# The order of the experts behind the fixed four, turned by seven places

## The chip, the cores and the metric

The kernel runs on one core of a Trainium2 chip. The metric is the time of one execution on the device in microseconds (us); the median of several executions is compared. Before the change it is 3153.19 us (three runs, 3151.4 to 3155.55).

## The reference

512 tokens of width 1024 go through two blocks of two layers each. The change touches the two expert layers (one in each layer of the second block), whose reference is, cut to what matters:

```python
def hier_moe(x, rg_w, rg_b, re_w, re_b, w_gu, w_down):
    g_p, g_idx = lax.top_k(softmax(t @ rg_w + rg_b), 1)          # one of 4 groups
    e_p, e_idx = lax.top_k(softmax(e_logits), MOE_TOPK)          # two of its 8 experts
    expert = (g_idx * MOE_EPG + e_idx).reshape(-1)               # 1024 assignments, 32 experts
    ...
    def expert_block(args):
        xb, e = args
        hg, hu = jnp.split(xb @ w_gu[e], 2, axis=-1)             # 1024 -> 512 + 512
        return (jax.nn.silu(hg) * hu) @ w_down[e]                # 512 -> 1024
    y = y * gate_buf[:, None]
    out = jax.ops.segment_sum(y, tok_buf, num_segments=n_tok + 1)[:n_tok]
```

The result doesn't depend on the order in which the experts are computed.

## The kernel before

`norm_moe` is one expert layer; it runs twice, at about 1660 to 2155 us and 2630 to 3120 us of the span. It normalizes, routes the tokens on the core, plans, and then goes through the 32 experts in an order that it worked out itself. The tokens of an expert are cut into blocks of 32 (`BLK`); an expert without tokens still has one block. For each block TensorE (`expert_block`) multiplies the gathered rows with the gate and up weights (line 2519), gathers the next block's rows (2504), and multiplies with the down weights (2529). ScalarE reads the gate half through a silu (2577) and copies the result out (2581), from where it is stored; VectorE multiplies and turns.

**Weights.** Each expert's weights are three loads ("units") of 2 MB: two of gate and up, one of down, 96 in all. SyncE issues them in the order in which the experts are computed (`load`, line 2403), into 11 places (`UNITS`), so that load u goes where load u - 11 was. It asks for it only when TensorE has finished with the older one: for the first gate-and-up unit or the down unit of an older expert it waits until that expert's last block has passed (`end_of`). Load 3e, 3e + 1 and 3e + 2 belong to the expert at place e, places counted from 0. The first ten loads are of experts 0 to 3, which hold places 0 to 3 always (`FIXED = 11 // 3 + 1 = 4`), so that they can be asked for before the routing is known; the rest waits for the plan.

**Order.** VectorE ranks the other 28 experts by number of blocks, the heaviest first (`key`, `higher`, `psRank`), and turns a rank r into a place behind the four: `15 r modulo 28` (lines 2670 to 2675). `turn` holds the place less 4, and from it come the begin of each expert's rows, its end (`plan`), and the list of experts by place (lines 2676 to 2701). So the heaviest comes fifth, and heavy and light ones alternate.

Counting the assignments that the reference's routing makes on its inputs gives the blocks of each place:

```
first expert layer, 50 blocks:  1 1 1 1 | 7 1 3 1 3 1 2 1 1 1 1 1 1 1 1 3 1 3 1 3 1 2 1 1 1 1 1 1
second expert layer, 51 blocks: 1 1 1 1 | 4 1 3 1 3 1 2 1 2 1 2 1 1 1 1 4 1 3 1 3 1 2 1 2 1 1 1 1
```

In the trace line 2577 has 102 executions: 50, 51, and one empty one, since ScalarE and VectorE take blocks in pairs. Behind the last block the rows stored are awaited and a barrier ends the stage; in the first layer the next mixer begins there, in the second the rows are combined and the output is stored.

Of the kernel before, what the change touches and what calls it, by code (L numbers as in the profile page):

```python
# [38 lines left out]
class Chain:  # L39
# [6 lines left out]
    def link(self, ins):  # L46
        self.n += 1
        ins.then_inc(self.sem, 1)
        self.eng.wait_ge(self.sem, self.n if self.base is None else self.base + self.n)
        return ins  # L50
# [1918 lines left out]
EXPERTS = GROUPS * EPG  # L1969
# [304 lines left out]
def norm_moe(B, layer, gain, bias, mixer=None):  # L2274
# [4 lines left out]
    nc, A, ACT, ALU = B.nc, B.A, B.ACT, B.ALU  # L2279
# [4 lines left out]
    with ExitStack() as st:  # L2284
# [6 lines left out]
        with ExitStack() as s2:  # L2291
# [31 lines left out]
            blocks = routing(EXPERTS).bitcast(I32)  # L2323
# [44 lines left out]
            turn, turnT, later, over = (L.rearrange("p c n -> p (c n)")[:, 32 * i:32 * i + 32] for i in range(4))  # L2368
            psRank, psBegin, psPlan = ps[:, 3, 128:160], ps[:, 3, 160:192], ps[0:1, 3, 192:256]
            FIXED = UNITS // PARTS + 1  # L2370
# [222 lines left out]
            def _(dve):  # L2593
                V = nc.vector
                chain = Chain(dve, chain_sem)
                link = chain.link
# [70 lines left out]
                                ALU.is_equal).then_inc(hot_ready, 1)  # L2667
                link(V.tensor_scalar(turn[:, 0:FIXED], iof[:, 0:FIXED], -float(FIXED), None, ALU.add))
                dve.wait_ge(rank_summed, 1)
                free, stride = EXPERTS - FIXED, 15  # L2670
                assert math.gcd(free, stride) == 1 and all(stride * r // free == stride * r * (65536 // free + 1) >> 16 for r in range(free))
                link(V.tensor_scalar(blocks, psRank, float(stride * (65536 // free + 1)), None, ALU.mult))
                link(V.tensor_scalar(blocks, blocks, 16, None, ALU.logical_shift_right))
                link(V.tensor_scalar(over[:], blocks, -float(free), None, ALU.mult))
                link(V.scalar_tensor_tensor(out=turn[:, some], in0=psRank[:, some], scalar=float(stride), in1=over[:, some], op0=ALU.mult, op1=ALU.add))
                link(V.transpose(turnT[head], turn[head]))
                V.tensor_tensor(later[head], turn[head], turnT[head], ALU.is_gt).then_inc(placed, 1)
# [1427 lines left out]
```

## Time and profile before

| | |
|---|---|
| median of three runs | 3153.19 us (3151.4 to 3155.55) |
| the profiled execution | 3155.49 us, its span 3153.6 us |
| PE busy | 2838.8 us, 90% of the span |
| DVE, ACT, POOL busy | 1427.8, 902.9, 326.1 us |
| moved by DMA | 638.92 MB, mean 203 GB/s |
| granted TensorE clock, mean | 0.963 of full speed |

The profile is of one execution, times in us from the start of its span. PE is TensorE, DVE VectorE, ACT ScalarE, POOL GpSimd; SPq is SyncE's queue, which issues the weight loads. In a timeline a row is: start, duration, engine, line of the kernel, operation, what is written and read, and in brackets how long the engine stood idle before it and what ended that. The `DMA share` of a window is the mean busy share of the 16 DMA engines (it can read 1.01 or 1.02 when they are full). `PEclk` is the granted TensorE clock as a share of full speed. Over the span the page shows the DMA engines full in two stretches, which are the two expert stages, and lightly used elsewhere.

### The profile page before, as it was taken

The numbers are of one execution on the slowest core, as the hardware profiler recorded it, in microseconds if no ns is written. First come the engines' busy times: TensorE is split into PE (matmuls) and PEld (weight loads), VectorE is DVE, ScalarE is ACT, GpSimd is POOL, SyncE is SP. The second block draws the span as 40 slices with busy tenths as digits, with TensorE's granted clock in tenths as the row PEclk, the third lists the DMA queues.
The fourth block names the chain that finished last, engine by engine and source line by source line (L and its number), as shares of the span: only waits on it lengthen the run. The fifth ranks groups of instructions, "written<-read, shape, count | busy, mean of one in ns | idle before, by whom it ended". The sixth has DMA issues, their size and how long they took to land. (4 is left out here: it accounts for less than half of the span.)

```text
span 3153.6 us, 64959 instructions
## 1 busy us (share of the span) xinstructions
PE 2838.8 (90%) x27341; PEld 2087.2 (66%) x27341; DVE 1427.8 (45%) x2504; ACT 902.9 (29%) x1584; POOL 326.1 (10%) x462
## 2 busy tenths in 40 slices
PE   7999999999999999999888986964889998996985
PEld 5866778887667888888665753642567866663652
DVE  5668677632774433222554221214696654221222
ACT  2256522221573222122542000004433342000002
POOL 2125311000500000000000000002022330000001
PEclk9999999999999999999999998986999999999997
DMA  9730257542323233422129999995123128999997
GB/s 286 205 81 2 55 185 247 155 110 71 86 59 105 80 98 86 126 75 88 74 87 407 381 425 427 425 426 202 50 65 84 43 63 331 424 425 428 425 426 287
DMA packets 380047, 638.92 MB, mean 203 GB/s; under 512 B 92668, under 2 KB 329889, under 8 KB 345769
## 3 DMA queue, kind: packets, MB, share of 16 engines
q1 hardware_dynamic: 341497, 560.04, 48.7%
q0 software_dynamic: 17056, 51.63, 4.5%
q10 hardware_dynamic: 21264, 23.88, 2.2%
q8 instruction: 181, 2.97, 0.4%
q14 instruction: 49, 0.40, 0.0%
HBM read 611.06 MB, written 24.38 MB: 201 GB/s over the span
## 5 line engine op out<-in xcount | busy, mean ns | idle before, releaser
L2720 DVE TENSOR_TENSOR moe_scratch<-masks_b,moe_ps 128x128 f32<-128x128 f32 x102 | 39.4, 387 | 637.9 <-ACT masks_b L2577 637.9
L2519 PE MATMUL moe_ps<-moe_ring,moe_scratch 128*32 128x256 f32 x3616 | 232.0, 407 | 84.8 <-DMA moe_ring<-in_moe_w_gu 75.1
L526 PE MATMUL chain_ps<-ffn_xhi,ffn_whi 128*128 128x512 f32 x704 | 274.3, 390 | 2.6 <-DVE ffn_xlo L748 1.6
L527 PE MATMUL chain_ps<-ffn_xlo,ffn_whi 128*128 128x512 f32 x704 | 273.9, 389 | 0.0
L528 PE MATMUL chain_ps<-ffn_xhi,ffn_wlo 128*128 128x512 f32 x704 | 273.9, 389 | 0.0
L2519 PEld LDWEIGHTS moe_ps<-moe_ring,moe_scratch 128*32 128x32 f32 x3616 | 137.1, 116 | 171.1 <-issue 87.2
L2504 PE MATMUL moe_ps<-xT,causal 128*32 128x256 f32 x3296 | 204.9, 387 | 0.0
L2577 ACT ACTIVATE masks_b<-moe_ps 128x128 f32<-128x128 f32 x102 | 28.4, 279 | 494.2 <-PE moe_ps L2519 492.2
L2504 PEld LDWEIGHTS moe_ps<-xT,causal 128*32 128x32 f32 x3296 | 125.8, 113 | 60.2 <-issue 9.5
L526 PEld LDWEIGHTS chain_ps<-ffn_xhi,ffn_whi 128*128 128x128 f32 x704 | 132.1, 188 | 31.3 <-issue 2.6
L528 PEld LDWEIGHTS chain_ps<-ffn_xhi,ffn_wlo 128*128 128x128 f32 x704 | 132.1, 188 | 27.5
L527 PEld LDWEIGHTS chain_ps<-ffn_xlo,ffn_whi 128*128 128x128 f32 x704 | 132.1, 188 | 27.2
L2581 ACT ACTIVATE moe_y<-moe_ps 128x256 f32<-128x256 f32 x102 | 39.2, 384 | 351.3 <-PE moe_ps L2529 351.3
L526 PE MATMUL chain_ps<-ffn_hhi,ffn_out_hi 128*128 128x512 f32 x352 | 137.7, 391 | 0.0
L528 PE MATMUL chain_ps<-ffn_hhi,ffn_out_lo 128*128 128x512 f32 x352 | 137.0, 389 | 0.0
L527 PE MATMUL chain_ps<-ffn_hlo,ffn_out_hi 128*128 128x512 f32 x352 | 137.0, 389 | 0.0
L2529 PE MATMUL moe_ps<-moe_ring,moe_scratch 128*32 128x256 f32 x2080 | 125.8, 379 | 12.3 <-issue 12.3
L1055 ACT ACTIVATE ffn_silu<-chain_ps 128x512 f32<-128x512 f32 x44 | 26.3, 598 | 359.0 <-PE chain_ps L528 359.0
L1035 DVE TENSOR_TENSOR ffn_silu<-ffn_silu,chain_ps 128x512 f32<-128x512 f32 x44 | 30.2, 687 | 203.4 <-ACT ffn_silu L1055 203.4
L2519 PE MATMUL moe_ps<-da_moe_units,moe_scratch 128*32 128x256 f32 x1472 | 93.5, 404 | 24.9 <-DMA da_moe_units<-in_moe_w_gu 21.0
L987 DVE SCALAR_TENSOR_TENSOR xT<-chain_ps,modT,xT 128x512 f32<-128x512 f32 x32 | 23.7, 750 | 202.2 <-PE chain_ps L528 202.2
L2529 PEld LDWEIGHTS moe_ps<-moe_ring,moe_scratch 128*32 128x32 f32 x2080 | 77.8, 110 | 49.1 <-issue 18.3
(804 smaller groups left out, 6093.1 us busy)
## 6 DMA issues: line engine op xcount, KB each, us to landing
moe_ring<-in_moe_w_gu SPq DMA_DIRECT2D x80, 2048.0 KB, 37.8
moe_ring<-in_moe_w_down SPq DMA_DIRECT2D x40, 2048.0 KB, 34.8
da_moe_units<-in_moe_w_gu SPq DMA_DIRECT2D x24, 2048.0 KB, 37.9
rw_AR<-in_moe_w_gu SPq DMA_DIRECT2D x24, 2048.0 KB, 40.2
ffn_came<-in_ffn_w_in SPq DMA_DIRECT2D x88, 512.0 KB, 5.3
da_moe_units<-in_moe_w_down SPq DMA_DIRECT2D x12, 2048.0 KB, 32.3
rw_AR<-in_moe_w_down SPq DMA_DIRECT2D x12, 2048.0 KB, 29.4
ffn_out_w<-in_ffn_w_out SPq DMA_DIRECT2D x16, 1408.0 KB, 7.0
```

The lines of the kernel that those rows point to most:

```text
L526: nc.tensor.matmul(out, high, self.xhi[k], start=(k == 0), stop=False)
L527: nc.tensor.matmul(out, high, self.xlo[k], start=False, stop=False)
L528: last = nc.tensor.matmul(out, low, self.xhi[k], start=False, stop=(k == self.kt - 1))
L987: nc.vector.scalar_tensor_tensor(out=x, in0=ps[:, o:o + 1], scalar=B.gate_col(layer, part, i * tiles + o), in1=x, op0=ALU.mult, op1=ALU.ad ...
L1035: nc.vector.tensor_tensor(gated[:, slot], gated[:, slot], ps[:, 1], ALU.mult).then_inc(h_chain, 1)
L1055: act_body=lambda i, slot, ps: nc.scalar.activation(gated[:, slot], ps[:, 0], ACT.Silu), dve_body=product)
L2504: last = nc.tensor.matmul(psX[j * BLK:(j + 1) * BLK].rearrange("p (q n) -> p q n", q=2), hot[:, c], rows_of(c)[:, j::4], start=(c == 0), s ...
L2519: last = nc.tensor.matmul(psGU[j * BLK:(j + 1) * BLK].rearrange("p (g a n) -> p g a n", g=2, a=2), xbT[:, k], cols[:, j], start=(k == 0), ...
L2529: last = nc.tensor.matmul(psY[j * BLK:(j + 1) * BLK], hT[:, k * BLK:(k + 1) * BLK], unit(PARTS * e + 2)[:, k, j * 256:(j + 1) * 256], star ...
L2577: nc.scalar.activation(gated, psG, ACT.Silu).then_inc(silu_done, 1)
L2581: nc.scalar.activation(y[:, s], psY, ACT.Copy).then_inc(y_taken, 1)
L2720: V.tensor_tensor(h.rearrange("p (a m i) -> p a i m", a=2, m=2), gated.rearrange("p (a i m) -> p a i m", a=2, m=2), psU.rearrange("p (a i ...
```

## The change

The place behind the fixed four becomes `(15 r + 7) modulo 28`. It is made from the rank in four VectorE operations as before; the first and the third get an added constant as second scalar.

```diff
--- before.py
+++ after.py
@@ -2667,11 +2667,11 @@
                                 ALU.is_equal).then_inc(hot_ready, 1)
                 link(V.tensor_scalar(turn[:, 0:FIXED], iof[:, 0:FIXED], -float(FIXED), None, ALU.add))
                 dve.wait_ge(rank_summed, 1)
-                free, stride = EXPERTS - FIXED, 15
-                assert math.gcd(free, stride) == 1 and all(stride * r // free == stride * r * (65536 // free + 1) >> 16 for r in range(free))
-                link(V.tensor_scalar(blocks, psRank, float(stride * (65536 // free + 1)), None, ALU.mult))
+                free, stride, shift = EXPERTS - FIXED, 15, 7
+                assert math.gcd(free, stride) == 1 and all((stride * r + shift) // free == (stride * r + shift) * (65536 // free + 1) >> 16 for r in range(free))
+                link(V.tensor_scalar(blocks, psRank, float(stride * (65536 // free + 1)), float(shift * (65536 // free + 1)), ALU.mult, ALU.add))
                 link(V.tensor_scalar(blocks, blocks, 16, None, ALU.logical_shift_right))
-                link(V.tensor_scalar(over[:], blocks, -float(free), None, ALU.mult))
+                link(V.tensor_scalar(over[:], blocks, -float(free), float(shift), ALU.mult, ALU.add))
                 link(V.scalar_tensor_tensor(out=turn[:, some], in0=psRank[:, some], scalar=float(stride), in1=over[:, some], op0=ALU.mult, op1=ALU.add))
                 link(V.transpose(turnT[head], turn[head]))
                 V.tensor_tensor(later[head], turn[head], turnT[head], ALU.is_gt).then_inc(placed, 1)
```

Every expert behind the four moves seven places back, and the last seven come first. The blocks by place become:

```
first expert layer:  1 1 1 1 | 2 1 1 1 1 1 1 7 1 3 1 3 1 2 1 1 1 1 1 1 1 1 3 1 3 1 3 1
second expert layer: 1 1 1 1 | 2 1 2 1 1 1 1 4 1 3 1 3 1 2 1 2 1 2 1 1 1 1 4 1 3 1 3 1
```

## Rows read from the trace of the kernel before

**Rows 1.** Windows, first expert layer: busy us and instructions per engine, granted clock, DMA.

```profile
core 0: us, PE busy (x) PEld busy (x) DVE busy (x) ACT busy (x) POOL busy (x), PEclk, DMA share, GB/s
1762.00:1782.00 20.00, 19.65 (x368) 14.04 (x360) 4.96 (x17) 1.99 (x6) 0.00 (x0) 1.00 0.63 248
1888.00:1957.00 69.00, 40.99 (x596) 21.44 (x585) 9.17 (x30) 3.31 (x10) 0.00 (x0) 0.87 1.01 428
1957.00:2054.00 97.00, 87.15 (x1548) 58.97 (x1552) 22.07 (x72) 7.96 (x24) 0.00 (x0) 0.98 1.01 426
2054.00:2152.00 98.00, 65.45 (x984) 36.97 (x980) 13.54 (x44) 4.91 (x15) 0.00 (x0) 0.88 0.98 411
```

**Rows 2.** Windows, second expert layer, around its three- and four-block experts.

```profile
2918.00:3017.00 99.00, 92.71 (x1667) 64.53 (x1668) 23.89 (x78) 8.62 (x26) 0.00 (x0) 0.98 1.01 425
```

**Rows 3.** Timeline of VectorE (start, us, line), the place computation, first layer.

```profile
1692.27 0.19 DVE L2672 TENSOR_SCALAR moe_ring<-moe_ps 128x32 int32<-128x32 f32 x1
...
1692.93 0.19 DVE L2675 SCALAR_TENSOR_TENSOR moe_ring<-moe_ps,moe_ring 128x28 f32<-128x28 f32 x1
```

**Rows 4.** Timeline of SyncE: seven loads of a down unit, when asked for.

```profile
1710.31 0.39 SPq L2403 DMA_DIRECT2D da_moe_units<-in_moe_w_down  x1
...
1774.12 0.38 SPq L2403 DMA_DIRECT2D da_moe_units<-in_moe_w_down  x1
...
1925.22 3.69 SPq L2403 DMA_DIRECT2D moe_ring<-in_moe_w_down  x1
...
2011.60 0.38 SPq L2403 DMA_DIRECT2D moe_ring<-in_moe_w_down  x1
...
2109.78 5.56 SPq L2403 DMA_DIRECT2D moe_ring<-in_moe_w_down  x1
...
2977.01 0.39 SPq L2403 DMA_DIRECT2D moe_ring<-in_moe_w_down  x1
...
3072.89 2.86 SPq L2403 DMA_DIRECT2D moe_ring<-in_moe_w_down  x1
```

**Rows 5.** DMA issues, the same seven loads in order; last column: us to landing.

```profile
da_moe_units<-in_moe_w_down SPq DMA_DIRECT2D x1, 2048.0 KB, 18.9
...
da_moe_units<-in_moe_w_down SPq DMA_DIRECT2D x1, 2048.0 KB, 7.5
...
moe_ring<-in_moe_w_down SPq DMA_DIRECT2D x1, 2048.0 KB, 41.9
...
moe_ring<-in_moe_w_down SPq DMA_DIRECT2D x1, 2048.0 KB, 33.5
...
moe_ring<-in_moe_w_down SPq DMA_DIRECT2D x1, 2048.0 KB, 42.4
...
moe_ring<-in_moe_w_down SPq DMA_DIRECT2D x1, 2048.0 KB, 29.5
...
moe_ring<-in_moe_w_down SPq DMA_DIRECT2D x1, 2048.0 KB, 41.4
```

**Rows 6.** Timeline of ScalarE: L2577 reads gate and up, L2581 reads the result.

```profile
1773.98 0.28 ACT L2577 ACTIVATE masks_b<-moe_ps 128x128 f32<-128x128 f32 x1 [3.07 <-PE moe_ps L2519]
...
1964.21 0.28 ACT L2577 ACTIVATE masks_b<-moe_ps 128x128 f32<-128x128 f32 x1 [9.62 <-PE moe_ps L2519]
...
1972.61 0.28 ACT L2577 ACTIVATE masks_b<-moe_ps 128x128 f32<-128x128 f32 x1 [2.99 <-PE moe_ps L2519]
...
1979.52 0.28 ACT L2577 ACTIVATE masks_b<-moe_ps 128x128 f32<-128x128 f32 x1 [3.07 <-PE moe_ps L2519]
...
2053.11 0.38 ACT L2581 ACTIVATE moe_y<-moe_ps 128x256 f32<-128x256 f32 x1 [3.17 <-PE moe_ps L2529]
...
2154.28 0.38 ACT L2581 ACTIVATE moe_y<-moe_ps 128x256 f32<-128x256 f32 x1 [3.83 <-PE moe_ps L2529]
...
3016.60 0.38 ACT L2581 ACTIVATE moe_y<-moe_ps 128x256 f32<-128x256 f32 x1 [3.18 <-PE moe_ps L2529]
...
3117.07 0.38 ACT L2581 ACTIVATE moe_y<-moe_ps 128x256 f32<-128x256 f32 x1 [3.77 <-PE moe_ps L2529]
```

## The prediction

> **What bounds the kernel now.** I read the windows first, then SyncE's load issues with their times to landing, then ScalarE's instructions in order of time. The windows show that the DMA engines are full in nearly every stretch of the expert stages, at 426 to 428 GB/s [rows 1] and 425 GB/s in the second layer [rows 2], while TensorE is busy only where heavy experts stand (87 of 97 us) and idles 40% of the time where light ones stand (41 of 69 us) [rows 1]. So an expert stage is a stream of 96 loads of 2 MB that must not pause, with TensorE behind it. Three things set its end, and the change can act on only these: the time of the loads, pauses in the stream, and the work that TensorE still has after the last load has landed.
>
> The stream pauses once. Between 1762 and 1782 us the DMA share is 0.63 where the windows around have 1.01 [rows 1]: (1.01 - 0.63) x 20 = 7.6 us lost. The cause is the seven-block expert at place 4 of the first layer. Load 23 goes where that expert's own first load lies, so SyncE may ask for it only when the seventh gate-and-up product is done: ScalarE reads that product at 1773.98 [rows 6], SyncE asks at 1774.12 [rows 4], and the load lands 7.5 us later [rows 5].
>
> The work behind the last load is small now, because the last experts have one block each: the last load lands at 2109.78 + 42.4 = 2152.2 and the last result is read at 2154.28, 2.1 us later; in the second layer 3072.89 + 41.4 = 3114.3 and 3117.07, 2.8 us [rows 4 to 6].
>
> **The change part by part.** *The place computation.* No instruction is added: two VectorE operations get a second scalar. The one-operation form took 0.19 us, and a neighbour with two operations and a PSUM operand also 0.19 us [rows 3]. It lies on the path to the plan, before any expert block; I take 0, with bounds of 0 and 0.1 us in a layer. All numbers in it are whole and below 2^24, so the places are exact; a rival that the order isn't what it says is not carried.
>
> *The pause moves and shrinks.* The heavy expert comes at place 11, behind seven light ones. TensorE is faster than the loads there (busy 41 of 69 us in such a run [rows 1]), so it eats up the stock that the routing phase left and then waits for each load. The heavy expert therefore starts as soon as its own loads land. What that does is seen at place 19 of the first layer, where a three-block expert follows a run of light ones: its third load lands at 1925.22 + 41.9 = 1967.1, and its third gate-and-up is read at 1979.52, 12.4 us later [rows 4 to 6]. Four blocks more at 6.91 us (1972.61 to 1979.52 [rows 6]) make 12.4 + 27.6 = 40.0 us. Before, the same distance was 1773.98 - (1710.31 + 18.9) = 44.8 us [rows 4 to 6], since TensorE was still behind. The ring lets the stream run the same number of loads ahead in both. So the pause shrinks by 44.8 - 40.0 = **4.7 us**. It doesn't vanish: the ninth load after the heavy expert's third would land 9 x 5.1 = 45.9 us after it (5.1 is (2152.2 - 2045.1) / 21 loads [rows 4, 5]), and asked at 40.0 + 0.1 it lands at 47.7, 1.8 us late, with the slow pickup behind it as now. Bounds: all 7.6 us saved; or 3.2 us, if the first heavy block starts 1.5 us slower (8.40 against 6.91 us [rows 6]). The four-block experts of the second layer make no pause: around the one at place 19 the share is 1.01 [rows 2], and by the same reckoning its last product is read 12.4 + 6.9 = 19.3 us after its third load, far ahead of the 38 us at which the stream would run dry.
>
> *The tail grows.* Both new orders end with blocks of ... 3, 1, 3, 1, 3, 1 (the second layer 4, 1, 3, 1, 3, 1). These very experts, in this sequence and behind the same run of light ones, stand at places 19 to 24 of the old order, so the trace holds the new ending in its middle. TensorE is busy for 87 of 97 us there [rows 1]: three blocks and one take about as long as their six loads, so the last three-block expert starts at most a little behind its loads, and the final expert's loads are all there before TensorE is through with it. In the first layer, place 24's third load lands at 2011.60 + 33.5 = 2045.1 and its result is read at 2053.11, 8.0 us later, against 2.1 at the present end: **+5.9 us**. In the second, 2977.01 + 29.5 = 3006.5 and 3016.60, 10.1 us, against 2.8: **+7.3 us** [rows 4 to 6]. In the second layer all 13 blocks run back to back, so it is what 13 blocks take less what 15 loads take; 0.7% between 425 and 428 GB/s [rows 1, 2] is 0.5 us of it. Nothing covers the tail: the next stage's first instruction stands behind a barrier after the last stored rows, so whatever the last block is late, all that follows is late.
>
> *What stays.* The number of blocks, of loads and of stores is the same; the fixed four and the first ten loads are untouched; where TensorE waits longer in light runs, the stream hides it.
>
> **The sum.** -4.7 + 5.9 + 7.3 + 0 = **+8.5 us**. The profiled execution took 3155.49 us and would take 3164.0; it lies 2.3 us above the median, 3153.19, so I predict 3153.19 + 8.5 = **3161.7 us**, +0.27%.
>
> **The rivals.**
> 1. *The pause vanishes wholly.* It decides at the moment of asking: if the ask comes by 45.9 - 7.5 = 38.4 us after the heavy expert's third load, 1.7 us before what I expect, the stream never runs dry and all 7.6 us are saved. For it: the stream spaces its loads a little wider when TensorE also stores a block each 6.91 us, and 1.7 us in 40 is little. Against: three blocks behind a wait took 12.4 us, and nothing makes the seven faster. Then -7.6 + 13.2 = +5.6 us, 3158.8, which is **not slower** by what can be told.
> 2. *The tail is hidden.* If what follows each expert stage could start before the last block is stored, the tail would cost nothing and the sum would be -4.7 us, 3148.5, and with rival 1 -7.6 us, 3145.6. Against: the barrier. That is the only way to "faster" that I see.
> 3. *TensorE is slower than in the middle of the old order.* Where it waits for loads the granted clock is 0.87 on the mean, between the two levels, and the first block behind a wait costs 8.40 us to the next instead of 6.91; in the busy stretch behind it the mean is 0.98 [rows 1, 6]. My sum has that one slow block in it, since the three-block expert had it too. If one block more were slow in the heavy expert and in each tail, it would be 3 x 1.5 = 4.5 us more: +13.0 us, 3166.2. The Trainium skill (TensorE: Matmul & The Clock Gate, "HAM oscillation — how this bites in real kernels") speaks against putting heavy work behind short bursts that wait for DMA: each wait makes the array start cold again. By that rule alone the light run ahead of the heavy expert costs a cold start there; the trace agrees that one block is slow and shows the second at the full step, so I keep one.
>
> **How the numbers follow.** Forecast 0.62, rival 1 0.20, rival 2 0.04, rival 3 0.09; the rest, 0.05, I split over the three outcomes. About 0.2%, 6.3 us, is what a measurement of this kernel can tell from no change. The forecast and rival 3 lie above it; but the forecast is only 2.2 us above, so part of its chance (0.04) goes to "within". Rival 1 is within 0.2%, and so is half of rival 2. That makes slower 0.62 - 0.04 + 0.09 + 0.02 = 0.69, within 0.20 + 0.04 + 0.02 + 0.01 = 0.27, faster 0.04. The bounds of the terms give 5.6 (all of the pause saved) to 13.7 - 3.2 + 0.1 + 0.1 = 10.7 us, so 3158.8 to 3163.9; with 2 us for the scatter of the runs before (3151.4 to 3155.55), 3156.8 to 3165.9. The range is 3156.5 to 3166.
>
> **What would show each step.** Right: in the first layer the DMA share dips once, near 1870 to 1890 us, by some 3 us; the last load lands near 2147.5 and the last result is read 8 us behind it; in the second the last load keeps its distance from the first and the last result is read 10 us behind it; the step from block to block of one expert stays 6.91 us. Wrong: no dip (rival 1); a second dip in either layer, behind the three-block experts, which would add its own loss; a result read 3 us behind the last load (the order is not the one I derived); the next stage starting at its old time (rival 2); second blocks of a heavy expert more than 7 us after the first (rival 3).

## The result

The changed kernel takes 3156.81 us (median of 20 executions, 3150.87 to 3161.08), the kernel before 3152.49 us (20, 3147.09 to 3155.55). The ratio is **1.0018**, 95% interval 1.0012 to 1.0024: slower by 5.7 us (3.8 to 7.6). The two medians alone differ by 4.3 us, inside that interval. Both have the same instructions on every engine, and the profiled executions took 3158.78 us (span 3157.0) and 3155.49 us (span 3153.6).

The windows of the changed kernel's first expert layer, which answer to [rows 1]:

```profile
core 0: us, PE busy (x) PEld busy (x) DVE busy (x) ACT busy (x) POOL busy (x), PEclk, DMA share, GB/s
1755.00:1833.00 78.00, 49.48 (x656) 25.25 (x652) 9.16 (x30) 3.31 (x10) 0.00 (x0) 0.81 1.01 427
1868.00:1888.00 20.00, 18.85 (x348) 11.49 (x344) 5.50 (x18) 1.99 (x6) 0.00 (x0) 1.00 0.87 347
2052.00:2148.00 96.00, 84.36 (x1481) 56.07 (x1477) 22.01 (x72) 7.74 (x24) 0.00 (x0) 0.96 0.97 406
```

The light run now stands first (1755 to 1833): TensorE idles there for 28.5 of 78 us while the DMA engines are full. The pause has moved behind the heaviest expert, to 1868 to 1888 us, and its share is 0.87 instead of 0.63: (1.01 - 0.87) x 20 = 2.8 us lost instead of 7.6. And the last stretch is now a busy one, 84 of 96 us, where it was 65 of 98.

Four loads of the changed kernel on SyncE: the third of the heaviest expert, the one that waits for it, and the last of either layer [rows 4].

```profile
1792.17 3.15 SPq L2403 DMA_DIRECT2D da_moe_units<-in_moe_w_down  x1
...
1875.69 0.38 SPq L2403 DMA_DIRECT2D da_moe_units<-in_moe_w_down  x1
...
2113.26 0.38 SPq L2403 DMA_DIRECT2D moe_ring<-in_moe_w_down  x1
...
3081.07 0.38 SPq L2403 DMA_DIRECT2D moe_ring<-in_moe_w_down  x1
```

Their times to landing, in the same order, in the last column [rows 5]:

```profile
da_moe_units<-in_moe_w_down SPq DMA_DIRECT2D x1, 2048.0 KB, 42.7
...
da_moe_units<-in_moe_w_down SPq DMA_DIRECT2D x1, 2048.0 KB, 7.3
...
moe_ring<-in_moe_w_down SPq DMA_DIRECT2D x1, 2048.0 KB, 33.3
...
moe_ring<-in_moe_w_down SPq DMA_DIRECT2D x1, 2048.0 KB, 29.5
```

ScalarE's reads in the changed kernel: the first two and the last two gate-and-up products of the heaviest expert, and the last result of either layer [rows 6].

```profile
1833.69 0.28 ACT L2577 ACTIVATE masks_b<-moe_ps 128x128 f32<-128x128 f32 x1 [11.34 <-PE moe_ps L2519]
...
1841.02 0.28 ACT L2577 ACTIVATE masks_b<-moe_ps 128x128 f32<-128x128 f32 x1 [2.99 <-PE moe_ps L2519]
...
1868.64 0.28 ACT L2577 ACTIVATE masks_b<-moe_ps 128x128 f32<-128x128 f32 x1 [2.99 <-PE moe_ps L2519]
...
1875.84 0.28 ACT L2577 ACTIVATE masks_b<-moe_ps 128x128 f32<-128x128 f32 x1 [3.35 <-PE moe_ps L2519]
...
2154.72 0.38 ACT L2581 ACTIVATE moe_y<-moe_ps 128x256 f32<-128x256 f32 x1 [3.18 <-PE moe_ps L2529]
...
3120.66 0.38 ACT L2581 ACTIVATE moe_y<-moe_ps 128x256 f32<-128x256 f32 x1 [3.26 <-PE moe_ps L2529]
```

The heaviest expert's third load lands at 1792.17 + 42.7 = 1834.9, and its seventh product is read at 1875.84, 41.0 us later (44.8 before). The last load of the first layer lands at 2113.26 + 33.3 = 2146.6 and the last result is read 8.1 us later (2.1 before); in the second layer 3081.07 + 29.5 = 3110.6 and 10.1 us (2.8 before).

### The profile page after: what moved, and what is told of

It reads as the page before. It is cut to its first block and busy times, and to the rows that moved or that the text cites. A ratio compares the mean times of both kernels' runs of the same rounds, so it can differ in the third digit from the quotient of the medians.

```text
span 3157.0 us, 64959 instructions
## 1 busy us (share of the span) xinstructions
PE 2843.0 (90%) x27341; PEld 2073.5 (66%) x27341; DVE 1427.9 (45%) x2504; ACT 903.2 (29%) x1584; POOL 325.9 (10%) x462
## 5 line engine op out<-in xcount | busy, mean ns | idle before, releaser
L2519 PE MATMUL moe_ps<-moe_ring,moe_scratch 128*32 128x256 f32 x3328 | 214.1, 408 | 74.9 <-DMA moe_ring<-in_moe_w_gu 63.8
L2519 PEld LDWEIGHTS moe_ps<-moe_ring,moe_scratch 128*32 128x32 f32 x3328 | 126.7, 116 | 156.5 <-issue 73.0
L2577 ACT ACTIVATE masks_b<-moe_ps 128x128 f32<-128x128 f32 x102 | 28.4, 278 | 500.2 <-PE moe_ps L2519 498.3
L2581 ACT ACTIVATE moe_y<-moe_ps 128x256 f32<-128x256 f32 x102 | 39.2, 384 | 352.1 <-PE moe_ps L2529 352.1
L2519 PE MATMUL moe_ps<-da_moe_units,moe_scratch 128*32 128x256 f32 x1600 | 104.1, 413 | 28.4 <-DMA da_moe_units<-in_moe_w_gu 25.3
L2529 PE MATMUL moe_ps<-moe_ring,moe_scratch 128*32 128x256 f32 x1824 | 110.2, 380 | 12.4 <-issue 12.3
L2519 PE MATMUL moe_ps<-rw_AR,moe_scratch 128*32 128x256 f32 x1536 | 95.4, 399 | 27.9 <-DMA rw_AR<-in_moe_w_gu 24.8
L987 DVE SCALAR_TENSOR_TENSOR xT<-chain_ps,modT,xT 128x512 f32<-128x512 f32 x32 | 23.7, 750 | 202.9 <-PE chain_ps L528 202.9
```

The costliest lines, as they stand in the source:

```text
L987: nc.vector.scalar_tensor_tensor(out=x, in0=ps[:, o:o + 1], scalar=B.gate_col(layer, part, i * tiles + o), in1=x, op0=ALU.mult, op1=ALU.ad ...
L2519: last = nc.tensor.matmul(psGU[j * BLK:(j + 1) * BLK].rearrange("p (g a n) -> p g a n", g=2, a=2), xbT[:, k], cols[:, j], start=(k == 0), ...
L2529: last = nc.tensor.matmul(psY[j * BLK:(j + 1) * BLK], hT[:, k * BLK:(k + 1) * BLK], unit(PARTS * e + 2)[:, k, j * 256:(j + 1) * 256], star ...
L2577: nc.scalar.activation(gated, psG, ACT.Silu).then_inc(silu_done, 1)
L2581: nc.scalar.activation(y[:, s], psY, ACT.Copy).then_inc(y_taken, 1)
```

## The experiments

All of them change only how a place is made from a rank, so each keeps all work and all instructions. What they change against the changed kernel is one line, line 2670. The theory is that of the prediction: two prices, a pause in the stream of loads that depends on how far TensorE is behind when the heaviest expert begins, and a tail that depends on how many blocks lie behind the last load. The rivals are the prediction's, and one more: that a turned order costs by itself.

Every row of this table is worked out from one profiled execution, from views like those shown above: a is the time from the first product read to the landing of the last load, b from there to the last result read, and "between" from the last result of the first layer to the first product of the second. "Pause" measures the first layer's pause by landings: from the landing of the load ahead of the one that waits for the heaviest expert to the landing of the third load behind that one. These are four loads, 4 x 5.1 = 20.4 us where nothing pauses. All are in us.

| kernel | pause | first layer a | b | a + b | between | second layer a | b | a + b |
|---|---|---|---|---|---|---|---|---|
| before | 28.3 | 449.5 | 2.1 | 451.6 | 517.8 | 442.2 | 2.8 | 445.0 |
| before, again | 29.4 | 449.6 | 2.1 | 451.6 | 517.1 | 442.1 | 2.2 | 444.3 |
| changed | 24.3 | 443.6 | 8.1 | 451.8 | 514.3 | 441.5 | 10.1 | 451.7 |
| changed, again | 23.7 | 443.0 | 8.3 | 451.3 | 517.6 | 441.6 | 10.9 | 452.5 |
| first layer only | 23.6 | 443.2 | 8.0 | 451.1 | 516.1 | 442.0 | 2.8 | 444.8 |
| second layer only | 29.1 | 449.6 | 2.1 | 451.8 | 517.1 | 441.8 | 10.5 | 452.3 |
| turned by 14 | 24.2 | 444.7 | 2.1 | 446.8 | 516.1 | 442.2 | 2.4 | 444.6 |
| stride 13 | 29.5 | 449.1 | 8.1 | 457.2 | 516.5 | 442.2 | 7.4 | 449.6 |
| turned by 21 | 23.8 | 443.5 | 27.5 | 470.9 | 515.8 | 441.7 | 9.5 | 451.2 |

**The first layer only.**

```diff
-                free, stride, shift = EXPERTS - FIXED, 15, 7
+                free, stride, shift = EXPERTS - FIXED, 15, 0 if layer else 7
```

> The new places in the first expert layer only; the second keeps the old order. Theory of the terms (pause shrinks, tail grows): in the first layer the pause shrinks by 4.0 to 4.7 us and the last result is read 8.1 us behind the last load instead of 2.1; together +0 to +1.3 us against the kernel before, ratio about 1.000 to 1.0004. Rival 1 (the whole pause saved): -1.7 us, and no dip of the DMA share between 1870 and 1890 us. Rival that the turned order costs by itself, in whatever layer: half of the whole change, about +3 us.

Measured: ratio 1.0002 (0.9993 to 1.0011). The last load lands 6.3 us earlier than in the old order and the tail takes 5.9 of it back. The DMA share between 1868 and 1888 us is 0.90, and the four loads at the pause take 23.6 us instead of 20.4, so the dip is there, and rival 1 (no pause at all) falls. That a turned order costs 3 us by itself in any layer (1.0009) is not excluded by this ratio, whose interval reaches 1.0011; but the first layer itself is no longer than before (451.1 against 451.6), and the run turned by 14, below, is faster.

**The second layer only.**

```diff
-                free, stride, shift = EXPERTS - FIXED, 15, 7
+                free, stride, shift = EXPERTS - FIXED, 15, 7 if layer else 0
```

> The new places in the second expert layer only. Theory of the terms: no pause in either order, the last result is read 10.1 us behind the last load instead of 2.8: +7.3 us, a little less (about 0.3 us for each block) because the stores of one more block lie behind the last load; ratio 1.0020 to 1.0023. Rival that the turned order costs by itself: about +3 us, 1.0009.

Measured: 1.0025 (1.0015 to 1.0035). The second layer is 452.3 us, 7.3 to 8.0 more than in the two executions of the kernel before, all of it behind the last load. So what the change costs, it costs in the second expert layer.

**Both kernels once more.** No edit.

> The changed kernel as it is, once more. It shows what of the two profiles repeats. Theory: the first layer from its first to its last block is 0 to 1.5 us longer than before, the second 6.5 to 7.5 us; the stretch between the layers, which was 3.5 us shorter in the first profile of the changed kernel, scatters by itself and comes back near the old length or anywhere within 4 us of it. Rival: the change shortens the stretch between the layers, and it is again about 514.3 us from the last result of the first layer to the first product of the second, against 517.8 before. Ratio 1.0018 to 1.0027.

> The kernel before, against itself. Ratio 1.000 within its interval; the interval says what 5 rounds can tell. The stretch between the layers: if it scatters by itself it differs here too by some us from 517.8; if the change had shortened it, it is 517.8 again within half a us. The pause of the first layer is 7.6 us again and the last results are read 2.1 and 2.8 us (within a us) behind the last loads.

Measured: the changed kernel 1.0021 (1.0012 to 1.0031), the kernel before against itself 1.0005 (0.9996 to 1.0014). The columns a and b repeat within 0.8 us. The changed kernel's second layer is 7.5 us longer than in the first profile before, as expected; its first layer was expected 0 to 1.5 us longer and is 0.4 us shorter. The stretch between the layers doesn't repeat: 514.3 and 517.6 with the same program. The 3.5 us by which it was shorter in the first profile of the changed kernel are scatter. The stretch ahead of the first layer scatters more: the first product is read at 1702.6 and 1703.0 us in the first pair of profiles (before, changed) and at 1695.6 and 1696.2 in the second. So the spans of two single profiles (3.4 us apart in the first pair, 8.2 in the second) say less of the change than the two layers do. What makes these stretches scatter was not looked for.

**Turned by 14: the gain without the tail.** The heaviest stands behind a light run here too, and the orders end with one-block experts.

```diff
-                free, stride, shift = EXPERTS - FIXED, 15, 7
+                free, stride, shift = EXPERTS - FIXED, 15, 14
```

> Turned by 14 places instead of 7, both layers: the heaviest comes behind a light run (place 18 of the first layer, 18 of the second), and the orders end with one-block experts. Theory of the terms: the pause shrinks as with 7 (the last load of the first layer lands about 443 us after the first product is read, against 449.6), and the tails stay short, 2 to 3.5 us; first layer -5 to -6.5 us, second 0 (within 1 us); ratio 0.998 to 0.9985, faster than both kernels. Rival that light experts ahead of the heaviest cost by themselves: not below 1.000.

Measured: 0.9984 (0.9975 to 0.9993), 5.0 us faster than the kernel before and some 11 us faster than the changed one. The window around its pause:

```profile
1976.00:1996.00 20.00, 19.20 (x356) 11.76 (x352) 5.49 (x18) 1.99 (x6) 0.00 (x0) 1.00 0.80 318
```

The last loads of its two layers on SyncE, their times to landing, and the last results on ScalarE:

```profile
2103.40 5.79 SPq L2403 DMA_DIRECT2D moe_ring<-in_moe_w_down  x1
...
3065.48 2.06 SPq L2403 DMA_DIRECT2D moe_ring<-in_moe_w_down  x1
```

```profile
moe_ring<-in_moe_w_down SPq DMA_DIRECT2D x1, 2048.0 KB, 42.5
...
moe_ring<-in_moe_w_down SPq DMA_DIRECT2D x1, 2048.0 KB, 40.8
```

```profile
2147.93 0.38 ACT L2581 ACTIVATE moe_y<-moe_ps 128x256 f32<-128x256 f32 x1 [4.72 <-PE moe_ps L2529]
...
3108.66 0.38 ACT L2581 ACTIVATE moe_y<-moe_ps 128x256 f32<-128x256 f32 x1 [3.89 <-PE moe_ps L2529]
```

The share of 0.80 is (1.01 - 0.80) x 20 = 4.2 us, smaller than the 7.6 of the old order but more than the 2.8 and 2.2 with 7 places. By the landings the pause is the same as with 7 (24.2 us against 23.6 to 24.3), so a share read over 20 us is a rough measure of it. The results are read 2147.93 - 2145.9 = 2.0 and 3108.66 - 3106.3 = 2.4 us behind the last loads (the table, from unrounded landings, has 2.1 for the first). The last load of the first layer was expected some 443 us after the first product and landed after 444.7; the difference lies outside the pause and stays open. Light experts ahead of the heaviest, by themselves, cost nothing that shows.

**Stride 13: the tail without the gain.** The heaviest is fifth as before, and both orders end with 3 1 3 1.

```diff
-                free, stride, shift = EXPERTS - FIXED, 15, 7
+                free, stride, shift = EXPERTS - FIXED, 13, 0
```

> Places 13 r modulo 28, both layers: the heaviest stands fifth, as before, and the orders end with 3 1 3 1 in both layers. Tail alone, without the gain. Theory: in the first layer the pause is there as before (some 8 us, behind load 22) and the last result is read 8.1 us behind the last load, +6.0 us; in the second the last two three-block experts alone do not run back to back with the loads, so the last result is read some 8 us behind the last load, +5.3 us; together +11.3 us, ratio 1.0036. Rival that what costs is the light run ahead of the heaviest: 1.000.

Measured: 1.0032 (1.0022 to 1.0041), 10.1 us. The window of the old pause in this kernel:

```profile
1762.00:1782.00 20.00, 19.62 (x367) 13.94 (x360) 4.76 (x16) 1.98 (x6) 0.00 (x0) 1.00 0.64 246
```

0.64 is the old pause, and so are the 29.5 us of its four loads. The tails are 8.1 and 7.4 us, so the layers are 5.6 and 4.6 to 5.3 us longer. The second tail was expected at 8; it is 0.6 us less. That the light run ahead of the heaviest is what costs (1.000 here) falls.

**Turned by 21: the tail made large.** The heavy run stands last.

```diff
-                free, stride, shift = EXPERTS - FIXED, 15, 7
+                free, stride, shift = EXPERTS - FIXED, 15, 21
```

> Turned by 21 places, both layers: the heavy run 7 1 3 1 3 1 2 (second layer 4 1 3 1 3 1 2) stands last. The tail made large. Theory, from block steps of 6.91 and 7.46 us and loads of 5.1: in the first layer the last result is read 28 us behind the last load (+26), the pause is 3 us as with 7 and the last load lands some 7 us earlier, together +19; in the second it is read 9.5 us behind (+6.7); sum +26 us, ratio 1.008. Rival that the place of the heaviest doesn't matter as long as the number of blocks is the same: as with 7, 1.002.

Measured: 1.0079 (1.0064 to 1.0095), 24.9 us. Its last loads, their times to landing, and its last results:

```profile
2127.20 0.38 SPq L2403 DMA_DIRECT2D moe_ring<-in_moe_w_down  x1
...
3094.26 0.38 SPq L2403 DMA_DIRECT2D moe_ring<-in_moe_w_down  x1
```

```profile
moe_ring<-in_moe_w_down SPq DMA_DIRECT2D x1, 2048.0 KB, 19.1
...
moe_ring<-in_moe_w_down SPq DMA_DIRECT2D x1, 2048.0 KB, 36.9
```

```profile
2173.71 0.38 ACT L2581 ACTIVATE moe_y<-moe_ps 128x256 f32<-128x256 f32 x1 [3.18 <-PE moe_ps L2529]
...
3140.74 0.38 ACT L2581 ACTIVATE moe_y<-moe_ps 128x256 f32<-128x256 f32 x1 [3.26 <-PE moe_ps L2529]
```

The results are read 2173.71 - 2146.3 = 27.4 (27.5 unrounded, as in the table) and 3140.74 - 3131.2 = 9.5 us behind the last loads, where 28 and 9.5 were worked out from the block steps and the load spacing alone. The last load of the first layer lands 6 us earlier than before, where 7 was expected. That only the number of blocks matters (1.002) falls.

## Why the prediction came out as it did

The direction and its cause were right, and the time of 3156.81 us lies in the range, 0.3 us above its lower end of 3156.5; that it lies inside at all owes something to the 2 us added for scatter, and so to luck. The size was 8.5 us against a measured 5.7 (3.8 to 7.6). The bound of 0.2%, 6.3 us, that the prediction set between "slower" and "within" lies inside the measured interval, and the measured ratio, 0.18%, lies just below it: "slower by over 0.2%" was given too large a chance. By the profiles the two layers together are 7.1 us longer: over the three executions in each order, the mean of a + b goes from 451.7 to 451.4 in the first layer and from 444.7 to 452.1 in the second. So 1.4 of the 2.8 us between 8.5 and 5.7 are in the first layer; the other 1.4, between 7.1 and 5.7, are within the interval.

- *No cost of the place computation*: nothing speaks against it. The instructions on lines 2672 to 2675 take 0.18 to 0.19 us each in both kernels. The time at which the first product is read (1702.96 us, against 1702.64) can't tell, since it scatters by 7 us.
- *The pause shrinks by 4.7 us*: right in mechanism and place, and nearly in size. SyncE was expected to ask for the waiting load 40.1 us behind the third load. It asked after 40.8, 40.2 and 40.2 us in the three executions with the new order, and the load came 7.3 to 7.6 us later. In the old order the seventh product was read 44.8, 45.8 and 45.3 us behind the third load; the forecast had read the shortest of these. By the landings (column "pause") the four loads take 28.9 us on the mean in the old order and 23.8 in the new, 5.1 less.
- *The time of the last load* came out earlier than the sum had it. It landed 5.9 to 6.6 us earlier in the three executions with the new order, 6.3 on the mean, not 4.7. The pause makes 5.1 of that. Another 1.0 arises before TensorE has any reordered expert: from the first product read to the landing of load 12, the first load of place 4, it is 16.3, 15.1 and 15.6 us in the old order and 14.9, 14.1 and 15.0 in the new. With 15.7 us in the kernel turned by 21 and 15.1 in the one with stride 13, that is most likely scatter, which no run shows by itself. The remaining 0.2 us is no more than the estimate for one more block stored after the last load has landed, four stores of 32 KB at 427 GB/s, 0.3 us; the prediction had set down the number of stores as unchanged and so worth nothing.
- *The tail of the first layer, +5.9*: measured 8.1 against 2.1, +6.0. *Of the second, +7.3*: 10.1 against 2.8, +7.3, and 10.9 against 2.2, +8.7, in the second pair of profiles. Reading the new end out of the middle of the old order was the step that carried the forecast.
- *Nothing covers the tail*: right. Rival 2 would have left the stretch between the layers shorter by the tail of 6 us wherever the first layer has the new order. It is 514.3, 517.6 and 516.1 with it and 517.8, 517.1 and 517.1 without; turned by 21, with a tail of 27.5 us, it is still 515.8.
- *Rival 1* needed the ask 38.4 us after the third load. It came after 1875.69 - 1834.9 = 40.8 us, and the dip stayed in all three executions with this order.
- *Rival 3* asked for one more slow block, 1.5 us, in the heaviest expert and in each tail. Its sign, a second block more than 7 us after the first, could not tell it from the forecast, whose own first step was 8.40 us; the three executions have 7.33, 7.22 and 8.52. What tells is the third product. It was expected 12.4 us behind the third load, and it was read 13.1, 12.4 and 12.4 us behind it. The tails have no such block either: 8.1, 8.3 and 8.0 us in the first layer (8.0 expected), and in the second 10.1, 10.9 and 10.5 (10.1 expected), 0.8 more at most.

In the first of these three profiles TensorE did start slowly. The second half of the heaviest expert's first gate-and-up product ran at a granted clock of 0.50, the lower of its two levels (1.2 and 2.4 GHz), behind a light run with a mean of 0.81, and took 3.4 us (first row, changed kernel). At place 19 of the old order the same half ran at 1.00 and took 1.75 us (second row, kernel before). The columns are those of [rows 1].

```profile
1829.99:1833.40 3.41, 3.41 (x33) 1.57 (x36) 0.00 (x0) 0.00 (x0) 0.00 (x0) 0.50 1.06 444
...
1962.21:1963.96 1.75, 1.75 (x33) 1.06 (x37) 0.00 (x0) 0.00 (x0) 0.00 (x0) 1.00 1.03 435
```

Of these 1.7 us only 0.6 are left at the third product, because the first block's down product needs the third load in any case: at place 19 of the old order it started at 1967.17, 0.1 us behind that landing, in the changed kernel at 1835.59, 0.7 us behind it. The steps behind it are 6.91 us, but for the last, which ScalarE reads 7.20 to 7.34 us behind the one before. TensorE's products stay 6.91 us apart there too; ScalarE reads late, since its four stores just before took 2.8 to 3.0 us to issue in the three profiles, against 1.75 at the same point of the old order. The Trainium skill's page TensorE: Matmul & The Clock Gate, section "HAM oscillation — how this bites in real kernels", warns of bursts between waits for DMA; here such a start costs 0 to 0.6 us, since the loads set the pace of such a run anyway.

## What to carry to other kernels

With uneven pieces of work behind a stream of loads through a ring, the order has two prices that can be read apart: where the largest piece fills the ring and stops the stream, and how much work lies behind the last load. The end of an order can often be priced from the same sequence in the middle of the old one. Here the order to take is heavy pieces behind light ones, but never a heavy one among the last: turned by 14 places it has both, and is 5.0 us (2.2 to 7.9) faster than the kernel before, the fastest of the orders that were run.

## What was not expected of the hardware

The stretch between the expert layers, with the same instructions, took 514.3 to 517.8 us in nine profiles, and the stretch ahead of the first 1695.6 to 1703.0, while the layers of one kernel repeated within 0.8 us. A change of 5 us in this kernel is seen better in the two layers than in the span of one profile.

Behind the pause the stream needs more than the one late landing to get its spacing back: in the changed kernel the load that waited landed 7.3 us behind the one before it, and the next 6.6 us behind that, where the spacing is 5.1. In all nine profiles that next load lands 6.1 to 6.7 us behind the one that waited. The changed kernel's first layer has two more spacings of 6.6 us, at loads 62 and 85, where the DMA engines are full (share 1.00), so a pause is not the only thing that makes one.
